# Two feed-forward blocks of a decoder step, with both of their matrix products as seven half-size products (Strassen's scheme in Winograd's form)

**Trace summary.** The page is one execution under the profiler, slowest core; times in us unless marked ns, Lnnn a source line. Parts: engine busy times, 40 slices in busy tenths (PEclk is TensorE's granted clock), DMA queues, the critical chain, the costliest instruction groups (busy, mean ns, idle before and its releaser), DMA issues. The chain is left out here.

```text
span 3909.9 us, 40122 instructions
## 1 busy us (share of the span) xinstructions
PE 3632.4 (93%) x17144; PEld 2472.7 (63%) x17144; DVE 1072.9 (27%) x1619; ACT 573.1 (15%) x1474; POOL 45.4 (1%) x63
## 2 busy tenths in 40 slices
PE   9998998668999999999999999997589999999996
PEld 5675566445666666666657687696246666666664
DVE  1226455783500000002220233134742000000222
ACT  1215133331210000001110111113112000000111
POOL 0000000110000000000000000000000000000000
PEclk9999799899999999999999999996679999999998
DMA  3110200884210111023311111104301100112322
GB/s 130 33 49 2 72 1 1 314 341 171 97 42 22 43 43 43 36 105 117 115 47 38 36 41 61 44 23 160 141 0 43 43 35 29 43 43 89 115 107 88
DMA packets 59853, 293.68 MB, mean 75 GB/s; under 512 B 5840, under 2 KB 17624, under 8 KB 42176
## 3 DMA queue, kind: packets, MB, share of 16 engines
q1 hardware_dynamic: 52752, 206.50, 15.0%
q0 software_dynamic: 6960, 85.14, 5.7%
HBM read 271.52 MB, written 20.10 MB: 75 GB/s over the span
## 5 line engine op out<-in xcount | busy, mean ns | idle before, releaser
L447 PE MATMUL ps<-arena 128*128 128x344 f32 x4224 | 1223.1, 453 | 8.8 <-issue 6.7
L447 PEld LDWEIGHTS ps<-arena 128*128 128x128 f32 x4224 | 804.2, 190 | 427.1 <-issue 7.7
L396 PE MATMUL ps<-arena 128*128 128x344 f32 x2688 | 787.8, 456 | 2.5 <-issue 1.7
L396 PEld LDWEIGHTS ps<-arena 128*128 128x128 f32 x2688 | 514.9, 192 | 270.1 <-issue 7.2
L1514 PE MATMUL ps<-arena 128*128 128x344 f32 x1152 | 346.3, 460 | 4.7 <-ACT arena L366 4.7
L493 DVE TENSOR_TENSOR arena<-arena,ps 128x344 f32 x120 | 61.6, 513 | 1049.0 <-ACT arena L482 1049.0
L1514 PEld LDWEIGHTS ps<-arena 128*128 128x128 f32 x1152 | 219.7, 193 | 117.9 <-issue 11.2
L412 DVE SCALAR_TENSOR_TENSOR arena<-arena,ps 128x344 f32<-128x344 f32 x96 | 48.4, 513 | 588.0 <-PE ps L396 588.0
L482 ACT ACTIVATE arena<-ps 128x344 f32<-128x344 f32 x120 | 54.8, 457 | 1055.5 <-PE ps L447 1055.5
L1525 PE MATMUL ps<-arena 128*128 128x256 f32 (+1 forms) x864 | 207.1, 397 | 0.0
L245 PE MATMUL ps<-arena 128*128 128x344 f32 x672 | 198.1, 458 | 9.0 <-DMA arena<-in_w_a 9.0
(11 more groups left out here) (274 smaller groups left out, 2474.4 us busy)
## 6 DMA issues: line engine op xcount, KB each, us to landing
arena<-in_w_fo SPq DMA_DIRECT2D x48, 1408.0 KB, 6.0
arena<-in_w_fi SPq DMA_DIRECT2D x44, 1024.0 KB, 4.8
arena<-in_w_out_a SPq DMA_DIRECT2D x24, 512.0 KB, 3.3
arena<-in_w_qk SPq DMA_DIRECT2D x24, 512.0 KB, 3.3
arena<-in_c SPq DMA_DIRECT2D x5, 2048.0 KB, 12.9
arena<-in_x SPq DMA_DIRECT2D x6, 1376.0 KB, 10.3
arena<-in_w_a SPq DMA_DIRECT2D x14, 512.0 KB, 3.2
out_dp<-arena SPq DMA_DIRECT2D x26, 256.0 KB, 2.7
```

The costliest lines, as they stand in the source:

```text
L396: mm = pe.matmul(ps[:, 3 * u + s // 2 % 3, 0:C], w[:, k, :], rhs(k)[:, chunk(c)], start=(k == 0), stop=(k == kt - 1))
L447: mm = pe.matmul(ps[:, 2 * b + g, 0:C], w[:, g, k, :], X[:, k, chunk(c)], start=(k == 0), stop=(k == KD - 1))
```

**Timings so far.**

| | us |
|---|---|
| median of three runs | 3911.99 |
| their range | 3909.95 to 3927.15 |
| the profiled execution's own time | 3911.74 |
| its span, first to last instruction | 3909.9 |
| TensorE busy in it | 3632.4 (93%) |
| VectorE busy | 1072.9 (27%) |
| ScalarE busy | 573.1 (15%) |

**Task.**

```python
def swiglu(x, w_in, w_out):                       # w_in 1024 x 5632, w_out 2816 x 1024
    gate, up = jnp.split(x @ w_in, 2, axis=-1)
    return (jax.nn.silu(gate) * up) @ w_out
...
x = layer_norm(DN_ALPHA * x + mix, ln_g[layer, 0], ln_b[layer, 0])
x = layer_norm(DN_ALPHA * x + swiglu(x, ffn_w_in[layer], ffn_w_out[layer]), ln_g[layer, 1], ln_b[layer, 1])
```

**Modification.** Both products of both blocks are computed in pairs of channel tiles: two input tiles (2j, 2j+1), two output tiles (gate and up of one hidden tile in the first product, output tiles 2m and 2m+1 in the second) and two halves of the tokens. For such a 2 x 2 x 2 block the old code does eight matmuls, the new one seven, named p1 to p7 in `products`, some of them on sums and differences of weight tiles (W1 to W4) and of token halves (T1 to T4), which VectorE makes. The tokens are cut into 0 to 687 (s = 0, halves of 344) and 688 to 1031 (s = 1, halves of 172).

In the first product a unit is a hidden tile and an s. Product by product, each over its four input pairs j, goes to a bank of its own, seven banks in all, and VectorE combines the seven results (`dve_evict_in`: seven additions and the multiplication by silu). W1 to W4 of a hidden tile are made once (`dve_w_in`), T1 to T4 of the whole input once for each s (`dve_t_in`). The weights of the next tile are made behind the evictions of the tile that frees the slot.

In the second product a group v is an s and an output pair m (v = 4s + m). All seven banks are open side by side over the 11 input pairs j, and VectorE makes W1 to W4 for each step (v, j) again, and T1 to T4 too when s = 0 (`dve_combine_out`), into rings of four (`WR`) and three (`TR`) buffers; for s = 1 the T are made once, in four large operations (`dve_t_last`). The bank results go to `X` in 11 operations (`dve_evict_out`).

LayerNorm: the two sums over channel tiles, formerly one reduction each, become three additions each (`dve_ln_add`); both ones-matmuls use bank 7. In the second product, the LayerNorms of chunks 0 and 1 run beside groups 4 to 7, where s = 1. In layer 1, all output tiles are stored after the second product. The projections of the mixers stay as they were.

```diff
+        def dve_ln_add(dve, n, low, high):
+            q = LN_SQ[n % 2]
+            link("dve", dve, dve.tensor_tensor(q[:, 0:4, :], low, high, ALU.add))
+            link("dve", dve, dve.tensor_tensor(q[:, 0:2, :], q[:, 0:2, :], q[:, 2:4, :], ALU.add))
+            dve.tensor_tensor(LN_S[n % 2], q[:, 0, :], q[:, 1, :], ALU.add).then_inc(ln_red, 1)
...
+                if n_ln == 0 and c == NCH - 1 and n in (6, 7):
+                    dve_t_in(dve, n_ln, 0, ((0, 1), (2, 3))[n - 6])
...
+        HALF = (C, C // 2)
+        TOK = (0, 2 * C)
+        UP_ORDER = ("p1", "p2", "p6", "p5", "p7", "p3", "p4")
+        IN_UNITS = [(0, 0), (1, 0), (0, 1), (1, 1)] + [(n, s) for n in range(2, KF) for s in range(2)]
...
+            return {"p1": (a11, b11), "p2": (a12, b21), "p6": (wc(CW2), tc(CT2)), "p5": (wc(CW1), tc(CT1)),
+                    "p7": (wc(CW3), tc(CT3)), "p3": (wc(CW4), b22), "p4": (a22, tc(CT4))}
...
+                for p in UP_ORDER:
+                    need(p)
+                    for j in range(4):
+                        mm = pe.matmul(ps[:, BANK[p], 0:HALF[s]], prod[j][p][0], prod[j][p][1], start=(j == 0), stop=(j == 3))
+                    mm.then_inc(st_m, 1)
...
+            pe.wait_ge(free[0], out_tiles)
+            pe.wait_ge(free[1], out_tiles)
+            pe_ln_sum(pe, n_ln, 2)
+            for q, (n, s) in enumerate(IN_UNITS[:4]):
+                pe.wait_ge(loaded[n], 16 * ((LB_FI0, LB_FI1)[l] // 2 + 1))
+                pe.wait_ge(st_w, W_IN[l] + 4 * (n + 1))
+                pe.wait_ge(st_t, T_IN[l] + 4 * (s + 1))
...
+                    if q and p == "p1":
+                        pe.wait_ge(st_g, G_IN[l] + 2 * (q - 1) + 1)
...
+                    if q == 0 and p == "p7":
+                        pe_ln_var(pe, n_ln, 2)
...
+        def act_ffn_in(act, l):
+            for q, (n, s) in enumerate(IN_UNITS):
+                act.wait_ge(st_m, M_IN[l] + 7 * q + 1)
+                act.copy(S_P[:, 0:HALF[s]], ps[:, BANK["p1"], 0:HALF[s]]).then_inc(st_g, 1)
+                act.wait_ge(st_e, E_IN[l] + 7 * q + 5)
+                act.activation(GATE[:, 0:2 * HALF[s]], GATE[:, 0:2 * HALF[s]], ACT.Silu).then_inc(st_g, 1)
...
+            dve_w_in(dve, l, 0)
+            if l:
+                dve_t_in(dve, n_ln, 0, range(4))
+            dve_ln_centre(dve, n_ln, 2)
+            dve_w_in(dve, l, 1)
+            dve_ln_squares(dve, n_ln, 2)
+            dve_ln_scale(dve, n_ln, 2)
+            for q, (n, s) in enumerate(IN_UNITS):
+                if q == 1:
+                    dve_t_in(dve, n_ln, 1, range(4))
+                if q == NQ - 1:
+                    dve_combine_out(dve, l, 0, 0)
+                    dve_combine_out(dve, l, 0, 1)
+                dve_evict_in(dve, l, q)
+                if s and n + 2 < KF:
+                    dve_w_in(dve, l, n + 2)
...
+                    pe.wait_ge(st_w, W_OUT[l] + 4 * (i + 1))
+                    if s == 0:
+                        pe.wait_ge(st_t, t_count(l, v, j))
...
+                for j in range(3 if v == 0 else lead(v), NKP):
+                    dve_combine_out(dve, l, v, j)
...
+                if v < 7:
+                    for j in range(lead(v + 1)):
+                        dve_combine_out(dve, l, v + 1, j)
+                dve_evict_out(dve, l, v)
...
             layer_ffn(1)
+            for tt in range(3):
+                pe_store(pe, tt)
             pe_ln_sum(pe, 3, 2)
+            pe_store(pe, 3)
+            pe_store(pe, 4)
             pe_ln_var(pe, 3, 2)
```

More of the change, by code:

```diff
@@ L193, in normed @@
             return lambda pe, c: pe.wait_ge(ln_out, (n * NCH + c + 1) * KD)
[L195 to L222, removed]
         A_ORDER = (8, 9, 10, 11, 12, 13, 4, 5, 6, 7, 0, 1, 2, 3)
@@ L437, in build @@
         H = at(A_L, KF, T)
[L438 to L450, removed]
-                mm.then_inc(ffn_ready, 1)
-            evicted = 3 + 3 * (tb_before // 2)
-            for s, (t, c) in enumerate(FFN_FIRST):
-                pe.wait_ge(loaded[t], 16 * (lb // 2 + 1))
-                pe.wait_ge(ffn_free, fb + s + 1)
-                if s < 2:
-                    pe.wait_ge(free[0], evicted + 11 + s)
-                if s in (1, 2):
-                    pe.wait_ge(free[1], evicted + 8 + 2 * s)
-                normed(n_ln)(pe, c)
-                step(t, c, s % 3, (lambda: pe_ln_sum(pe, n_ln, 2)) if s == 0 else None)
-                if s == 1:
-                    pe_ln_var(pe, n_ln, 2)
@@ new lines, in k_used, with sp_ffn_out @@
+        def k_used(eng, l, v, j):
+            if j < NKP - 1:
+                eng.wait_ge(st_k, 80 * l + 10 * v + j + 1)
+            else:
+                eng.wait_ge(st_m, M_OUT[l] + 7 * (v + 1))
+        def sp_ffn_out(sp, l):
+            for v in range(8):
+                m = v % 4
+                for h in range(2):
+                    if v:
+                        k_used(sp, l, v - 1, (5, 10)[h])
+                    else:
+                        sp.wait_ge(st_m, M_IN[l] + 7 * (IN_UNITS.index((KF - 2 + h, 1)) + 1))
+                    src = io["w_fo"][8 * l + 2 * m:8 * l + 2 * m + 2, :, 1536 * h:1536 + 1280 * h]
+                    sp.dma_start(FO_W[h], src.rearrange("o p n -> p o n")).then_inc(loaded[h], 16)
@@ new lines, in pe_ffn_in, with need @@
+                    pe.wait_ge(st_w, 8 * i + W_IN[l] + 4 * u + 4)
+                    for s in range(2):
+                        def need(p):
+                            if p == "p1":
+                                pe.wait_ge(st_g, 8 * i + G_IN[l] + 2 * (2 * u + s - 1) + 1)
+                            else:
+                                pe.wait_ge(st_e, 28 * i + E_IN[l] + 7 * (2 * u + s - 1) + IN_FREES[p])
+                        unit(u, s, need)
+        def act_ffn_in(act, l):
[4 more added lines that the diff above has]
+                act.activation(GATE[:, 0:2 * HALF[s]], GATE[:, 0:2 * HALF[s]], ACT.Silu).then_inc(st_g, 1)
@@ new lines, in act_ffn_out @@
+        def act_ffn_out(act, l):
+            n_ln = 2 * l + 1
+            for v in range(8):
+                s = v // 4
+                if v in (4, 6):
+                    act_ln_squares(act, n_ln, (v - 4) // 2)
+                if v in (5, 7):
+                    act_ln_scale(act, n_ln, (v - 5) // 2, l, 1)
+                act.wait_ge(st_m, M_OUT[l] + 7 * v + 1)
+                if v:
+                    act.wait_ge(st_e, E_OUT[l] + 11 * (v - 1) + 3)
+                act.copy(S_P[:, 0:HALF[s]], ps[:, BANK["p1"], 0:HALF[s]]).then_inc(st_g, 1)
@@ L2025, in build @@
         LB_FO0 = LB_FI0 + KF
-        LB_G = [LB_FO0 + 24 + 10 * g for g in range(3)]
+        LB_G = [LB_FO0 + 16 + 10 * g for g in range(3)]
         LB_OUTC = LB_G[2] + 10
```

388 lines of the change are left out of this document (309 added, 79 removed).

**After the run.** Faster: a run takes 5.4% less time than it did.

The changed kernel takes 3702.68 us (median of four runs, 3701.88 to 3705.62) beside 3914.07 us of the kernel before on the same chip (3909.95 to 3927.15): a ratio of 0.946, 95% interval 0.943 to 0.948, so 5.4% faster. The forecast was 3697 us, with a range from 3675 to 3765.

What follows compares the result with a forecast made beforehand. TensorE, busy nearly throughout the four feed-forward stretches (1853 of 3909.9 us), was taken as the bound; 61.3 + 58.0 + 35.9 + 39.4 + 8.0 + 4.5 + 7.4 = 214.5 off 3911.7 gave 3697 us, range 3675 to 3765.

Steps and rivals of the forecast that it cites:

- Products: Feed-forward products on TensorE: narrow instructions 0.146 us apart, products alone 112.3 us less per block, 224.6 in all.
- The rival on loads: Narrow matmuls: stationary loads bound them at 0.38 us each, 166 us more, 3863; chance 0.05.
- VectorE in the second product: Second products: VectorE needs 34 us in a wide group against TensorE's 44.5, about 18.5 against 22.4 in a narrow one; hidden.
- The allowance for steps behind LayerNorm operations: Narrow groups of the second product: 1.5 us for steps that wait behind a LayerNorm operation.
- the rule of the Trainium skill weighed in the prediction: VectorE, wide groups: the next operation starts only once the pipeline has emptied; a step takes 3.2 us, a group 43.
- Starts: First products' starts: TensorE idles 9.2 us (layer 0) and 15.8 (layer 1), then 6.3; first products 61.3 and 58.0 us less.
- the clock after a wait: TensorE at the first products' starts: each long wait costs 1.7 us of clock.
- The rival of doubled starts: First products' starts: T, W and LayerNorm hold each other up, starts cost double, 37.6 us more, 3735; chance 0.10.
- Projections of the mixers: Mixer projections: additions in place of reductions shorten TensorE's waits, 8.0 us less.
- After layer 0's block: LayerNorm chain of chunk 2 after layer 0's block: 26.7 us to its first tile instead of 31.2, 4.5 less.
- Tail: The chain over all engines at the kernel's end: 35 us against 42.4, 7.4 less.
- The slower rival: Narrow products: bank waits drop TensorE's clock to 0.5, 536 us more, 4233, slower than before; chance 0.05.

Runs made afterwards that it cites:

- the last experiment: Changed kernel with each narrow product cut from 172 to 96 columns, leaving out the other results: 3603.07 us.
- two edits of order: Changed kernel with ScalarE's copy of p1 ahead of LayerNorm's gain and bias, 3686.84 us; then also unit 0's p1 and p2 ahead of the first ones-matmul, 3678.95 us.
- the copy moved: Changed kernel with ScalarE's copy of unit 0's p1 issued ahead of LayerNorm's gain and bias: 3686.84 us, ratio 0.941.

**Why the prediction was right.**

The mechanism was right and the sum was 8 us too favourable: 214.5 us less were forecast, 206.4 of span were measured. By its terms:

- *Products.* 0.146 us for a narrow instruction: measured 0.146. The second products came out as forecast (271.7; 272.1 and 272.2). The rival on loads falls with the same row, and the last experiment puts the floor at 113 ns or less.
- *VectorE in the second product.* 34 us in a wide group: measured 34.1, and shown to be hidden with 4.5 us more in each. For the narrow groups 18.5 were forecast, measured 72.35/4 = 18.1. That agreement is in part luck: a narrow step was put at 4 x 0.2 us, but its last operation (L688) needs the one just ahead of it (L683) and starts 0.32 us behind it, so that a step takes 0.94 us (1831.18 to 1832.12). The allowance for steps behind LayerNorm operations was 1.5 us in each block; the row shows 1.5 in both together; with the additions no VectorE operation there lasts over 3.03 us. By the rule of the Trainium skill weighed in the prediction (VectorE: DVE Perf Modes, "The DRAIN you can't avoid") a step would take the sum of its durations, 4 x 0.50 + 4 x 0.28 = 3.1 us. The trace disagrees with that, with 2.52; it agrees with the exception that the same section makes, that an operation which is not held starts earlier.
- *Starts.* Idle times 9.3 and 15.6 us (forecast 9.2 and 15.8), then 6.0 in both (6.3). The first products were 557.1 and 562.8 with them (555.3 and 561.9). What was mis-sized is the clock after a wait: 1.7 us was taken for each, but the first 40 instructions took 14.83 - 11.73 = 3.1 us more in layer 0 and 14.48 - 11.73 = 2.8 in layer 1, and behind the waits ahead of unit 1 about 2 more each. The rival of doubled starts falls.
- *Projections of the mixers:* from 118.2 to 117.0 us in layer 0 and from 69.9 to 63.5 in layer 1, 7.6 less of the 8.0 forecast. *After layer 0's block:* 27.4 (forecast 26.7). *Tail:* 35.6 (forecast 35).
- *Not forecast:* what lies ahead of layer 0's projection, with unchanged code, took 2.8 us more. In the other profiled executions with the same code up to there, layer 0's first product began between 1058.0 and 1067.8, so this lies within what such executions differ by.
- *The slower rival* (low clock in narrow products) falls: the granted clock is 0.99 to 1.00 in all four products. The page named there (the Trainium skill, TensorE: Matmul & The Clock Gate, "A second HAM failure mode: psum-queue depth-cycling") says that cycling through banks leaves gaps that move the clock; here seven banks rotate and no gap is seen, so the case it describes did not arise.

What the prediction did not see is that its two parts need each other: it put the additions at 8.0 + 4.5 + 7.4 and some 4 us at the starts, and they are worth 36 to 41, of which 18.5 are in the second products. It never asked what the old reductions would do to a VectorE that has to deliver a step's operand sums every 2 us.

**What to carry to other kernels.**

When work goes from a full engine to an idle one, compare two things for each stretch: the sum of the new work with the time of the bounding engine (only the excess counts), and the longest time in which the helping engine makes none of it (here the length of one instruction) with the lead that its buffers give. A reduction that cost nothing before can stop the bounding engine afterwards. And look at the order at the start of a block: two edits of order, with no work taken away, gave another 24 us.

**What was not expected of the hardware.**

The time of an f32 matmul instruction hardly falls with its columns any more below some width between 172 and 64: 289 ns at 344 columns, 146 at 172, 111 to 113 at 96, 107 at 64. And after an idle stretch of 9 us TensorE lost 3.1 us in its first 40 instructions (14.83 us instead of 11.73, granted clock 0.79). In the execution with the copy moved, whose program is the same up to there, it lost 1.6 (13.34 us, granted clock 0.88): how much the clock gives away after a wait differs from one execution to the next.
